# A causal convolution as block-Toeplitz products: from 8 phases and 16 channels to 16 phases and 8 channels

### Which function is being tuned?

```python
h = rms_norm(x, norm1_g[l])
proj = h @ w_in[l]                      # u_a, v_a, val_b, gate_b: 512 columns each
u, v = gelu(u_a), layer_norm(gelu(v_a)) # mixer A: spatial gating in chunks of 128 positions
a_out = u * (tril(w_s[h]) @ v + b_s)

g = val_b * sigmoid(gate_b)             # mixer B
c = causal_depthwise_conv1d(g, conv_w)  # width 31, per channel
c = c + conv_b
b_out = silu(layer_norm(c))             # over each of 4 groups of 128 channels

x = x + concat([a_out, b_out]) @ w_out[l]
x = x + relu(rms_norm(x, norm2_g[l]) @ w_ff1[l])**2 @ w_ff2[l]
# after both layers: a final rms_norm
```

### What does the change do?

The number of phases goes from 8 to 16 and that of the channels in one product from 16 to 8. The sizes derived from it: `GA` from 8 to 16, `NM` from 256 to 128, `NQ` from 5 to 3, `HALO` from 4 to 2, `NS` from 40 to 48, and a group's blocks of taps from 5120 to 6144 columns. The evacuation and the swish after it, which have a scalar per set of channels, are issued per set. The tap buffer holds one layer's taps and is loaded again for the second layer, and two small tiles (`CSB`, `MEAN`) leave the buffer that they shared with the taps.

```diff
-PH = 8
-CH = 16
+PH = 16
+CH = 8
 GA = 128 // CH
 NM = TP // PH
+NB = 512 // NM
+CL = 128 // PH
+NCG = 1024 // CH
 NQ = (KW - 1 + PH - 1) // PH + 1
 HALO = NQ - 1
 NS = NQ * PH
...
-NTAP = 64 * NS
+NTAP = NCG // 2 * NS
+NTO = GA * NQ * 128
...
-    TAPS = sb("TAPS", [128, 64, NS], BF16)
+    TAPS = sb("TAPS", [128, NCG // 2, NS], BF16)
+    CSB = sb("CSB", [128, 2, NM], BF16)
+    MEAN = sb("MEAN", [128, 2, NM], F32)
...
-        return ap.rearrange("p (j n c) -> p n j c", j=PH, c=16)[:, 4 * t:4 * t + 4, :, :]
+        return ap.rearrange("p (j n c) -> p n j c", j=PH, c=CL)[:, 4 * t:4 * t + 4, :, :]
...
-    taps_of = lambda s, gi: xflat16(tslot(s, gi))[:, 0:5120]
-    csq_of = lambda s, gi: xflat16(tslot(s, gi))[:, 5120:7168]
-    cs_of = lambda s, gi: xflat16(tslot(s, gi))[:, 7168:7424]
-    mean_of = lambda s, gi: xflat(tslot(s, gi))[:, 3712:3968]
+    taps_of = lambda s, gi: xflat16(tslot(s, gi))[:, 0:NTO]
+    csq_of = lambda s, gi: xflat16(tslot(s, gi))[:, NTO:NTO + 2048]
+    cs_of = lambda s, gi: CSB[:, gi % 2, :]
+    mean_of = lambda s, gi: MEAN[:, gi % 2, :]
...
         def conv(s, gi):
             for k in range(4):
-                take(("ps_conv", s, gi, k), ("cev", s, gi, 2 * k + 1), 4 + k)
+                take(("ps_conv", s, gi, k), ("cev", s, gi, NB * k + NB - 1), 4 + k)
...
-                    pe.wait_ge(*at("tap_dve" if (s, gi) == (0, 0) else "tap_pool", s, gi, a // 4))
+                    pe.wait_ge(*at("tap_dve" if (s, gi) == (0, 0) else "tap_pool", s, gi, a // (GA // 2)))
...
-                o = bank(4 + a // 2)[:, (a % 2) * NM:(a % 2 + 1) * NM]
+                o = bank(4 + a // NB)[:, (a % NB) * NM:(a % NB + 1) * NM]
                 for q in range(NQ):
                     ins = mm(o, lhsT=taps[:, (a * NQ + q) * 128:(a * NQ + q + 1) * 128], rhs=GPC[:, gi, a, HALO - q:HALO - q + NM],
                              start=(q == 0), stop=(q == NQ - 1))
...
             for a in range(GA):
                 i = ((s % 2) * 4 + gi) * GA + a
-                vec.scalar_tensor_tensor(out=cc(gi)[:, a * NM:(a + 1) * NM], in0=bank(4 + a // 2)[:, (a % 2) * NM:(a % 2 + 1) * NM],
+                vec.scalar_tensor_tensor(out=cc(gi)[:, a * NM:(a + 1) * NM], in0=bank(4 + a // NB)[:, (a % NB) * NM:(a % NB + 1) * NM],
                                          scalar=CBC[:, i:i + 1], in1=mean_of(s, gi), op0=ALU.add, op1=ALU.add
                                          ).then_inc(*up("cev", s, gi, a))
...
-        lg = ((s % 2) * 4 + gi) * GA
+        n, h = GA // 2, NTO // 2
         return engine.tensor_tensor(
-            out=taps_of(s, gi)[:, k * 2560:(k + 1) * 2560].rearrange("p (q c j) -> p q c j", c=CH, j=PH),
...
+            out=taps_of(s, gi)[:, k * h:(k + 1) * h].rearrange("p (q c j) -> p q c j", c=CH, j=PH),
...
+                if s == 0 and r == 5:
+                    for k in range(2):
+                        pool.wait_ge(*at("tap_pool", 0, 3, k))
+                        pool.wait_ge(*at("tap_dve", 0, 0, k))
+                    gp.dma_start(out=TAPS[:].rearrange("p a s -> p (a s)"), in_=tp_d[:, NTAP:2 * NTAP]
+                                 ).then_inc(*up("taps", 1, by=16))
```

More of the change, by code:

```diff
@@ L32 @@
 NS = NQ * PH
-O_G1, O_G2, O_GF, O_SLG, O_SLB, O_CB, O_CG, O_CBE = 0, 16, 32, 40, 48, 56, 120, 184
-NPV = 248
+O_G1, O_G2, O_GF, O_SLG, O_SLB, O_CB, O_CG, O_CBE = 0, 16, 32, 40, 48, 56, 56 + NCG, 56 + 2 * NCG
+NPV = 56 + 3 * NCG
 T_WS, T_BIAS = 0, 1024
 NPT = 2048
-NTAP = 64 * NS
+NTAP = NCG // 2 * NS
+NTO = GA * NQ * 128
 class Events:
@@ L85, in build_pass @@
     pt_d = nc.dram_tensor("pt", [128, NPT], F32, kind="ExternalInput").ap()
-    tp_d = nc.dram_tensor("tp", [128, NTAP], F32, kind="ExternalInput").ap()
+    tp_d = nc.dram_tensor("tp", [128, 2 * NTAP], F32, kind="ExternalInput").ap()
     outT = nc.dram_tensor("outT", [D, T], F32, kind="ExternalOutput").ap()
     xsd = nc.dram_tensor("xsd", [D, TP], F32, kind="Internal").ap()
-    tapd = nc.dram_tensor("tapd", [8, 128, 5120], BF16, kind="Internal").ap()
+    tapd = nc.dram_tensor("tapd", [8, 128, NTO], BF16, kind="Internal").ap()
     wmd = nc.dram_tensor("wmd", [128, 1024], BF16, kind="Internal").ap()
@@ L114, in build_pass @@
     CBS = sb("CBS", [128, 8], F32)
-    CBC = sb("CBC", [128, 64], F32)
+    CBC = sb("CBC", [128, NCG], F32)
     ST = sb("ST", [128, 16, 6], F32)
@@ L617, in tap_build @@
                 dve.wait_ge(*at("h", "n1", 0, 1, 7))
-            dve.wait_ge(*at("taps"))
+            dve.wait_ge(*at("taps", s % 2))
             dve.wait_ge(*at("mask"))
@@ L671, in vector_program @@
                                       ).then_inc(*up("const", "njf"))
-                    vec.tensor_reduce(out=CBS[:], in_=PV[:, O_CB:O_CB + 64].rearrange("p (g a) -> p g a", a=GA), op=ALU.add,
+                    vec.tensor_reduce(out=CBS[:], in_=PV[:, O_CB:O_CB + NCG].rearrange("p (g a) -> p g a", a=GA), op=ALU.add,
                                       axis=AX.X).then_inc(*up("const", "cbs"))
@@ L687, in vector_program @@
                 vec.tensor_tensor(out=CBC[:].rearrange("p (g a) -> p g a", a=GA),
-                                  in0=PV[:, O_CB:O_CB + 64].rearrange("p (g a) -> p g a", a=GA),
+                                  in0=PV[:, O_CB:O_CB + NCG].rearrange("p (g a) -> p g a", a=GA),
                                   in1=bank(place["ps_cb",])[:, 0:8].unsqueeze(2).to_broadcast([128, 8, GA]), op=ALU.add
@@ L999, in emit_taps @@
     def emit_taps(engine, s, gi, k):
-        lg = ((s % 2) * 4 + gi) * GA
+        n, h = GA // 2, NTO // 2
         return engine.tensor_tensor(
-            out=taps_of(s, gi)[:, k * 2560:(k + 1) * 2560].rearrange("p (q c j) -> p q c j", c=CH, j=PH),
-            in0=TAPS[:, lg + 4 * k:lg + 4 * k + 4, :].rearrange("p a (q j) -> p (a q) j", j=PH).unsqueeze(2).to_broadcast([128, 20, CH, PH]),
-            in1=MASK[:].unsqueeze(1).unsqueeze(3).to_broadcast([128, 20, CH, PH]), op=ALU.mult)
+            out=taps_of(s, gi)[:, k * h:(k + 1) * h].rearrange("p (q c j) -> p q c j", c=CH, j=PH),
+            in0=TAPS[:, gi * GA + n * k:gi * GA + n * k + n, :].rearrange("p a (q j) -> p (a q) j", j=PH).unsqueeze(2).to_broadcast([128, n * NQ, CH, PH]),
+            in1=MASK[:].unsqueeze(1).unsqueeze(3).to_broadcast([128, n * NQ, CH, PH]), op=ALU.mult)
     def gpsimd_program():
@@ L1058, in tap_build @@
                 pool.wait_ge(*at("h", "n1", 1, (1, 3)[gi], 7))
-            pool.wait_ge(*at("taps"))
+            pool.wait_ge(*at("taps", s % 2))
             pool.wait_ge(*at("mask"))
@@ L1072, in gpsimd_program @@
         pool.wait_ge(*at("xl1_7"))
-        gp.dma_start(out=TAPS[:].rearrange("p a s -> p (a s)"), in_=tp_d).then_inc(*up("taps", by=16))
+        gp.dma_start(out=TAPS[:].rearrange("p a s -> p (a s)"), in_=tp_d[:, 0:NTAP]).then_inc(*up("taps", 0, by=16))
         gp.memset(ONESJ[:], 0.0).then_inc(*up("onesj", 0))
@@ L1086, in gpsimd_program @@
         ws = PT[:, T_WS:T_WS + 1024].rearrange("p (a j m) -> p a j m", a=8, j=PH)
-        gp.affine_select(out=WMN.rearrange("p (a j m) -> p a j m", a=8, j=PH), in_=ws, pattern=[[0, 8], [1, PH], [PH, 16]],
+        gp.affine_select(out=WMN.rearrange("p (a j m) -> p a j m", a=8, j=PH), in_=ws, pattern=[[0, 8], [1, PH], [PH, CL]],
                          compare_op=ALU.is_ge, fill=0.0, base=0, channel_multiplier=-1).then_inc(*up("wmn"))
@@ L1229, in sync_program @@
         for j in range(PH):
-            dma(out=WM[16 * j:16 * j + 16].rearrange("p a t -> p (a t)"), in_=wmd.rearrange("(m j) c -> j m c", j=PH)[j]
+            dma(out=WM[CL * j:CL * j + CL].rearrange("p a t -> p (a t)"), in_=wmd.rearrange("(m j) c -> j m c", j=PH)[j]
                 ).then_inc(*up("wm", by=16))
@@ L1311, in per_channel @@
     def per_channel(a):
[L1312 to L1315, removed]
+        return np.repeat(f(a).reshape(NCG, CH).T, PH, axis=0)
+    pv[:, O_CB:O_CB + NCG] = per_channel(inp["conv_b"])
+    pv[:, O_CG:O_CG + NCG] = per_channel(inp["conv_ln_g"])
+    pv[:, O_CBE:O_CBE + NCG] = per_channel(inp["conv_ln_b"])
     def position(a):
-        return np.ascontiguousarray(a.reshape(a.shape[:-1] + (16, PH)).swapaxes(-1, -2)).reshape(a.shape)
+        return np.ascontiguousarray(a.reshape(a.shape[:-1] + (CL, PH)).swapaxes(-1, -2)).reshape(a.shape)
     pt = np.zeros((128, NPT), np.float32)
@@ L1322, in prep_shared @@
     pt[:, T_BIAS:T_BIAS + 1024] = np.broadcast_to(position(f(inp["sgu_b"]).reshape(8, 128)).reshape(1, 1024), (128, 1024))
-    cw = f(inp["conv_w"]).reshape(2, KW, 32, CH)
-    tp = np.zeros((CH, PH, 64, NS), np.float32)
+    cw = f(inp["conv_w"]).reshape(2, KW, NCG // 2, CH)
+    tp = np.zeros((CH, PH, NCG, NS), np.float32)
     for j in range(PH):
-        tp[:, j, :, j:j + KW] = cw[:, ::-1].transpose(3, 0, 2, 1).reshape(CH, 64, KW)
+        tp[:, j, :, j:j + KW] = cw[:, ::-1].transpose(3, 0, 2, 1).reshape(CH, NCG, KW)
     return {
@@ L1333, in prep_shared @@
         "pt": pt,
-        "tp": tp.reshape(128, NTAP),
+        "tp": tp.reshape(128, 2 * NTAP),
```

(4 more changed lines are left out.)

### Where does the old version spend its time?

How to read it: one execution, slowest core, us unless ns; L and a number is a source line. 1 busy time by engine, 2 the same in 40 slices (tenths; PEclk the granted TensorE clock), 3 DMA queues, 4 the chain that set the end, 5 groups by cost and what they waited for, 6 DMA issues and landing times.

```text
span 2687.0 us, 36676 instructions; the slowest of 8 cores (2681.7 to 2687.0 us)
## 1 busy us (share of the span) xinstructions
PE 2599.0 (97%) x12448; PEld 1209.2 (45%) x12448; DVE 1363.8 (51%) x2044; ACT 873.0 (32%) x1405; POOL 460.6 (17%) x382
## 2 busy tenths in 40 slices
PE   6899999999999999999999999999999999999998
PEld 2344444444454444444445444444445544444443
DVE  2676444644457544564545653364443754346434
ACT  4283113311346211332245522231122741123113
POOL 2312002210240100421220110130011020023001
PEclk9899999999999999999999999999999999999999
DMA  9476646746648555777476754584546665548451
GB/s 200 132 174 130 89 63 141 111 66 90 127 129 214 82 82 76 154 125 129 79 153 184 172 81 69 92 174 68 87 87 164 153 133 80 77 86 156 72 79 63
DMA packets 252307, 310.90 MB, mean 116 GB/s; under 512 B 5728, under 2 KB 204512, under 8 KB 249952
## 3 DMA queue, kind: packets, MB, share of 16 engines
q0 software_dynamic: 168624, 168.44, 43.9%
q1 hardware_dynamic: 83504, 140.12, 16.4%
HBM read 415.89 MB, written 61.08 MB: 178 GB/s over the span
## 4 chain that ended last, share of the span: by engine, by line
PE 83%; DVE 5%; ACT 4%; issue 3%; DMA 3%; POOL 1%; SPq 0%; DVEq 0%; ACTq 0%; POOLq 0%
PE ps L381 32%; PE ps L371 29%; PE ps L292 7%; PE ps L360 6%; DVE H L507 3%; PE ps L337 3%; PE ps L330 2%; PE ps L309 2%; DMA GP<-spd 2%; ACT GP L864 1%; DVE VF L637 1%; POOL SQN L1045 1%; PE ps L277 1%; DMA PV<-pv 1%; ACT RT L894 1%
## 5 line engine op out<-in xcount | busy, mean ns | idle before, releaser
L371 PE MATMUL ps<-H,W 128*128 128x512 bf16 x4096 | 899.3, 379 | 9.6 <-DVE H L507 9.4
L381 PE MATMUL ps<-VF,W 128*128 128x512 bf16 x4096 | 893.8, 379 | 2.8 <-DVE VF L637 2.8
L894 ACT ACTIVATE RT<-ps 128x512 f32<-128x512 f32 x512 | 303.8, 597 | 1148.6 <-PE ps L371 1111.0
L371 PEld LDWEIGHTS ps<-H,W 128*128 128x128 bf16 x4096 | 400.5, 98 | 499.2 <-issue 24.4
L381 PEld LDWEIGHTS ps<-VF,W 128*128 128x128 bf16 x4096 | 400.1, 98 | 489.3 <-issue 10.3
L648 DVE TENSOR_TENSOR X<-ps,X 128x512 f32<-128x512 f32 x512 | 353.9, 691 | 492.6 <-PE ps L381 491.1
L637 DVE TENSOR_TENSOR VF<-ps,RT 128x512 bf16<-128x512 f32 x512 | 351.9, 690 | 474.1 <-ACT RT L894 474.1
L1029 POOL DMA_DIRECT2D W<-w_ff x128 | 112.9, 882 | 1524.1 <-PE ps L371 615.3
L796 ACT ACTIVATE SQN<-X 128x512 f32<-128x512 f32 (+1 forms) x320 | 194.6, 626 | 316.9 <-DVE X L648 116.9
L1045 POOL TENSOR_TENSOR SQN<-SQN 128x512 f32<-128x512 f32 (+1 forms) x180 | 240.8, 1338 | 295.1 <-ACT SQN L796 279.9
L292 PE MATMUL ps<-H,W 128*128 128x512 bf16 x1024 | 239.5, 390 | 16.1 <-DVE H L507 15.1
(11 more groups left out here) (77 smaller groups left out, 1129.3 us busy)
## 6 DMA issues: line engine op xcount, KB each, us to landing
W<-w_ff POOLq DMA_DIRECT2D x128, 1024.0 KB, 10.5
X<-xT SPq DMA_DIRECT2D x24, 1024.0 KB, 14.9
W<-w_out POOLq DMA_DIRECT2D x16, 1024.0 KB, 13.2
xsd<-X SPq DMA_DIRECT2D x16, 1024.0 KB, 6.1
X<-xsd SPq DMA_DIRECT2D x16, 1024.0 KB, 14.2
outT<-X SPq DMA_DIRECT2D x16, 1024.0 KB, 12.8
W<-w_in POOLq DMA_DIRECT2D x14, 1024.0 KB, 11.6
tapd<-X SPq DMA_DIRECT2D x8, 1280.0 KB, 8.4
```

What stands on the lines that cost most here:

```text
L371: ins = mm(bank(b), lhsT=W[:, slot(r), dc, (hc % 4) * 128:(hc % 4 + 1) * 128], rhs=H[:, dc, tsl(t)], start=(dc == 0), stop=(dc == 7))
L381: ins = mm(bank(b), lhsT=W[:, slot(r), hc, (dco % 4) * 128:(dco % 4 + 1) * 128], rhs=Fb[:, t % 2, hc, :], start=(hc == 0), stop=(hc == 7))
L894: activation(out=RT[:, r % 4, :], in_=bank(place["ps_ff1", s, q, t, hc]), func=AF.Relu).then_inc(*up("relu", s, q, t, hc))
```

### What were the times without the change?

| | |
|---|---|
| time, median | 2689.93 us (lowest 2688.4) |
| the profiled execution: its own time, its span | 2688.12 us, 2687.0 us |
| span of the eight cores | 2681.7 to 2687.0 us |
| TensorE matmuls (PE) | 2599.0 us busy, 97% of the span, 12448 of them |
| TensorE weight loads (PEld) | 1209.2 us, 45% |
| VectorE (DVE) | 1363.8 us, 51% |
| ScalarE (ACT) | 873.0 us, 32% |
| GpSimd (POOL) | 460.6 us, 17% |
| DMA packets | 252307, of them 5728 under 512 B |
| granted TensorE clock, mean of the core | 0.993 |

### What happened to the run time?

Slower: a run takes 1.8% more time than it did.

| | before | after |
|---|---|---|
| time | 2688.4 us (median) | 2734.0 to 2738.2 us |
| ratio, 95% interval | | 1.0176 [1.016, 1.0191] |
| the profiled execution: its own time, its span | 2688.12 us, 2687.0 us | 2738.19 us, 2736.9 us |
| span of the eight cores | 2681.7 to 2687.0 us | 2716.9 to 2736.9 us |

The kernel became slower by 47 us. The median of all six runs after, 2790.45 us, is higher because in three of them the cores of one die or of both ran much of the time at a lower clock; such runs of either kernel are left out of the ratio.

The account below looks back on a forecast made before the run. The prediction took TensorE, busy for 97% of the span, to bound the kernel: 2690 - 25 (convolution) + 9 (swish) + 4 (later evacuations and transfers) = 2678 us, range 2660 to 2700.

Parts of the forecast that it names:

- The convolution gets 25 us shorter on TensorE: In the convolution, 40 matmuls of 256 columns per group and step become 48 of 128; TensorE loses 25 us.
- a column taken out is time gained unless a neighbour becomes late: In the mixing stage TensorE walks one fixed list, so removed convolution columns save time unless a neighbour becomes late.
- The swish costs 39 us more, the evacuation 19: In pieces of half the width, ScalarE's swish goes from 64.7 to 104 us, VectorE's evacuation from 51.5 to 70.
- half of two groups' share, 9 us: Before the projection of u, half of the 19 us that two swishes add over four steps lands: 9 us.
- Evacuations and transfers cost 4 us: Later evacuations and transfers add 4 us to the path.
- The strongest way to slower: All 39 us ScalarE, 19 us VectorE, 37 us doubled transfers on the path: 2760 us; slower by over 2%: 0.04.

### Why was the prediction wrong?

The forecast was 2678 us, slightly faster; the kernel took 2734 to 2738 us, 1.0176 times the time before. The main cause is the swish: with a scale and a bias per set of channels, 16 sets instead of 8 make 256 pieces of 128 columns of it instead of 128 of 256, which adds 35.5 us to ScalarE (64.7 to 100.2 us). It costs the kernel about 36 us: TensorE waits longer for ScalarE, and its matmuls run slower behind these waits. Shown from both sides: the kernel before with its swish cut into 16 pieces, and nothing else, took 1.0132 times its time (36 us more), and the changed kernel with the swish in 8 pieces (both sets of a pair with the scale and bias of the first) fell from 1.0176 to 1.0068.

The kernel works in four steps, and the change acts in the stage of each step from the first convolution to the output projection. Its length, summed over the four steps, with the time that matmuls ran and the rest, in which TensorE waited (one profiled execution each, mean of the cores named, us; the stretch is explained below):

| kernel | cores | length | matmuls | waits |
|---|---|---|---|---|
| before | all eight | 410.7 | 386.1 | 24.7 |
| before, swish in 16 pieces | all eight | 447.5 | 400.0 | 47.5 |
| changed, swish in 8 pieces | the four without the stretch | 402.4 | 362.6 | 39.7 |
| changed, first taps built earlier | all eight, none with the stretch | 438.6 | 376.3 | 62.3 |
| changed | all eight, six with the stretch | 449.5 | 387.9 | 61.7 |

- **The convolution gets 25 us shorter on TensorE, and a column taken out is time gained unless a neighbour becomes late.** The first half is right: 75.5 to 52.2 us, 23 us, at 68 ns a matmul where 66 were taken. In the second half it is the condition that decided: with the swish in 8 pieces the matmuls of the stages fell by 23.5 us, but neighbours did become late, the waits grew by 15.0 us (a stop of some 3 us told of below is among them), and about 8 us were kept. Most of the new waits stand before the convolution itself, 22.0 us against 9.4, for banks, transfers and taps.
- **The swish costs 39 us more, the evacuation 19.** Right: 35.5 and 16 us.
- **Of the swish, half of two groups' share, 9 us, lands on the path.** This is the step that failed. The sum asked which swish TensorE was already seen waiting for, and found those of the last two of a step's four groups of channels, before the projection of u. But ScalarE works one list: the first group's swish stands ahead of gelu(V), an activation of mixer A, the second's ahead of the logarithm of the variance and the last gelu(V), and each of these empties a bank or makes a statistic that TensorE needs a few us later. In the kernel before with the swish in 16 pieces, 22.8 of the 35.6 us added to ScalarE came out as waits, and 13.9 us were added by matmuls that ran slower: in steps 1 to 3 the mean granted clock of the stages fell from 1.00 to between 0.95 and 0.98. The sum had no term for that clock. The term was 36 us, not 9; it is made of two unlike parts, so its nearness to the 35.6 us is no sign that there was no slack at all.
- **Evacuations and transfers cost 4 us.** Of the right size, as far as it could be seen, and perhaps too low. With the evacuation alone back in 8 pieces the changed kernel took 1.0168 [1.0124, 1.0211], no measurable gain; with the swish in 8 pieces as well, the stages took 396.8 us against 402.4 (cores without the stretch). The transfer into phases took 4.5 us against 4.6, with runs half as long, and 4.6 to 5.7 us in the variants of the changed kernel.
- **The term that was missing** is the first step's clock. The taps of the first group, a fifth larger, were ready later (VectorE 12.51 us against 9.81), and the first half of the convolution was done sooner (1.51 against 2.35 us). So TensorE stopped for 3.69 us where it had barely waited, and on six cores the granted clock then lay at 0.81 for some 160 us: the stretch. With those taps built earlier the changed kernel took 1.0119, so stop and stretch cost about 15 us; the same stop put into the kernel before cost 1.0065, 17 us.
- **The strongest way to slower** (all the added ScalarE and VectorE work on the path, transfers doubled, 2760 us) had the right engine in it. It was given 4 chances in 100 for over 2%, and the kernel was slower by 1.8%.

Together: 36 us of swish and 15 us of the stop and its stretch, less the 8 us that the shorter convolution kept, are 43 us, against 47 measured. The 4 us between are not assigned; single cores of one execution differ by more. With swish and evacuation both in 8 pieces the one run with no core in the stretch took 2681.1 us, 7 us under the kernel before.

### What carries over to other kernels?

A layout that makes one engine's work smaller can cut another's into more instructions: count the pieces of every operation with a scalar per piece, and price them by the rows before the matmuls. On an engine that works one list for several users, time added to any item delays all that stand behind it; look at how much slack each of them has, not only at the waits that the profile already shows. Where a producer finishes just as its consumer needs it, both the faster consumer and the slower producer open a gap, and a gap on TensorE can cost several times its length in clock: a stop of 3.6 us put into the kernel before cost 17 us. So price a wait on TensorE with the matmuls behind it, and not by its own length.

### What did the runs show of the hardware?

- Behind a wait of TensorE the granted clock fell for a few us. In the kernel before with the swish in 16 pieces, after a wait of 3.85 us, it was 0.50 from 2181 to 2185 us and 1.00 from 2187 us on, and 32 matmuls took 9.66 us instead of 7.07.
- On some cores a second fall followed such a stop. After the stop of the first convolution (2.4 to 4.5 us on the cores concerned) the clock fell, came back, and some 10 us after the matmuls had gone on lay at 0.81 for about 160 us, with matmuls going on. In the profiled executions it was seen on two to six cores, in the changed kernel and its variants that have the stop and in the kernel before with the stop put in, and not in the kernel before or in the changed kernel with its taps built earlier. The length of the stop doesn't tell which cores get it: in the changed kernel 3.1 to 4.4 us with it, 3.3 and 3.5 us without. Nor is it bound to the first step: with the evacuation in 8 pieces two cores had it in step 1, behind a wait of 3.86 us, while a wait of 3.85 us in step 3 of the kernel before with the swish in 16 pieces brought only the short fall. What decides is open. The Trainium skill ("TensorE: Matmul & The Clock Gate", section "Seeing it yourself") describes a peak-current limit at 13/16 of the clock (81.2%) that takes a whole die and holds while the load lasts. By the level the trace agrees; but here single pairs of a die's cores kept 1.00 (cores 2 and 3 after), and the clock came back while the load went on. That the stretch is this limit is not shown by these runs.
- Two instructions of VectorE took 31 and 3 times their length while GpSimd built taps. In step 0 of the changed kernel, the same copy of 32 columns ahead of GpSimd's second batch of taps (four instructions, 122.62 to 145.76 us) and in it, with the product of the whole group, which takes 2.28 us elsewhere:

```profile
115.51 0.17 DVE L558 COPY TAIL<-GP 128x32 bf16<-128x32 bf16 x1
...
127.97 5.26 DVE L558 COPY TAIL<-GP 128x32 bf16<-128x32 bf16 x1
134.02 6.59 DVE L583 TENSOR_TENSOR X<-X,MEAN 128x2048 f32<-128x2048 f32 x1 [0.79 <-ACT MEAN L849]
```

  The Trainium skill ("SBUF — State Buffer", section "Who interferes with whom") says that a copy in VectorE's two-port mode and a GpSimd instruction hold each other off for a whole instruction, and that a VectorE instruction with two inputs in SBUF contends with a GpSimd instruction that reads SBUF. By the times the trace agrees (5.26 against 0.17 us, 6.59 against 2.28); that the copy ran in that mode is not shown. It was so in the kernel before as well (3.93 and 4.95 us for the same two), so it explains little of the change.
